# Sums of squares one row later, pool sums in other portions, x load ahead of the y store

**Profiler page.** One profiled execution on the slowest core, in us unless ns is written; L12 is line 12 of the kernel. 1 busy time (PEld: TensorE's weight loads), 2 busy tenths in 40 slices (PEclk: granted clock), 3 DMA queues, 4 the chain that ended last, 5 costly groups with the idle time before them and its releaser, 6 DMA issues.

```text
span 2753.3 us, 45005 instructions; the slowest of 8 cores (2740.9 to 2753.3 us)
## 1 busy us (share of the span) xinstructions
PE 2501.2 (91%) x16668; PEld 1566.7 (57%) x16668; DVE 848.0 (31%) x1788; ACT 614.0 (22%) x1474; POOL 196.1 (7%) x375
## 2 busy tenths in 40 slices
PE   4999986699999997999999998657999999969997
PEld 2556552356666665666556665234666666636665
DVE  2221535432132214321322144553221322243213
ACT  3111126121111113212221113612111211122111
POOL 0001100000000000000000110000000000000000
PEclk9999996899999999999999998579999999979999
DMA  9444430134434441344564454012443444413442
GB/s 207 82 68 67 64 52 1 31 55 75 79 55 85 73 74 32 56 77 76 116 121 72 73 84 71 1 16 39 77 71 61 77 70 69 66 28 61 66 74 66
DMA packets 72405, 184.96 MB, mean 67 GB/s; under 512 B 9376, under 2 KB 24032, under 8 KB 72160
## 3 DMA queue, kind: packets, MB, share of 16 engines
q0 software_dynamic: 53424, 157.18, 35.9%
q1 hardware_dynamic: 18768, 24.90, 3.6%
HBM read 329.25 MB, written 11.99 MB: 124 GB/s over the span
## 4 chain that ended last, share of the span: by engine, by line
PE 81%; DVE 8%; ACT 5%; issue 3%; DMA 3%; DVEq 0%; ACTq 0%; SPq 0%
PE ps_gupair L359 66%; PE ps_bk L359 15%; DMA sb_xs<-xin 2%; ACT sb_reg L407 2%; ACT sb_sqr L407 2%; DVE sb_st L822 1%; DVE sb_hT L380 1%; DVE sb_rp L380 1%; DVE sb_xs L380 1%; DVE sb_xs L375 1%; DVE sb_ovl L375 1%; DVE sb_reg L388 0%; DVE sb_rp L388 0%; DMA y_main<-sb_reg 0%; DVE sb_reg L380 0%
## 5 line engine op out<-in xcount | busy, mean ns | idle before, releaser
L359 PE MATMUL ps_gupair<-sb_hT,sb_wring 128*128 128x384 bf16 (+4 forms) x9504 | 1477.6, 318 | 25.9 <-DVE sb_ovl L375 21.4
L359 PEld LDWEIGHTS ps_gupair<-sb_hT,sb_wring 128*128 128x128 bf16 x9504 | 930.3, 98 | 561.4 <-issue 47.7
L375 DVE TENSOR_TENSOR sb_ovl<-sb_rp,ps_gupair 128x384 bf16<-128x384 f32 (+5 forms) x580 | 304.8, 526 | 1027.6 <-PE ps_gupair L359 1002.5
L407 ACT ACTIVATE sb_rp<-ps_gupair 128x384 f32<-128x384 f32 (+4 forms) x528 | 247.9, 470 | 999.4 <-PE ps_gupair L359 999.2
L359 PE MATMUL ps_gupair<-sb_ovl,sb_wring 128*128 128x384 bf16 (+4 forms) x2304 | 391.1, 319 | 7.0 <-DVE sb_ovl L375 3.7
L359 PE MATMUL ps_bk<-sb_ovl,sb_wring 128*128 128x384 bf16 (+4 forms) x2304 | 388.3, 318 | 0.0
L407 ACT ACTIVATE sb_sqr<-sb_xs 128x384 bf16<-128x384 f32 (+4 forms) x336 | 164.7, 501 | 828.3 <-DVE sb_xs L380 556.4
L359 PEld LDWEIGHTS ps_gupair<-sb_ovl,sb_wring 128*128 128x128 bf16 x2304 | 216.9, 98 | 120.4 <-issue 9.8
L359 PEld LDWEIGHTS ps_bk<-sb_ovl,sb_wring 128*128 128x128 bf16 x2304 | 218.1, 98 | 115.3 <-issue 1.3
L327 POOL DMA_DIRECT2D sb_wring<-wgu x176 | 93.0, 530 | 1648.0 <-PE ps_gupair L359 1441.6
L359 PE MATMUL ps_bk<-sb_onesD,sb_sqr 128*128 128x1 bf16 (+2 forms) x984 | 76.8, 166 | 118.3 <-ACT sb_sqr L407 116.5
(11 more groups left out here) (102 smaller groups left out, 764.4 us busy)
## 6 DMA issues: line engine op xcount, KB each, us to landing
sb_wring<-wgu POOLq DMA_DIRECT2D x176, 512.0 KB, 6.2
sb_wring<-wd POOLq DMA_DIRECT2D x128, 352.0 KB, 5.3
sb_wring<-wmi POOLq DMA_DIRECT2D x46, 256.0 KB, 5.2
y_main<-sb_reg SPq DMA_DIRECT2D x4, 1536.0 KB, 13.8
sb_xs<-xin SPq DMA_DIRECT2D x3, 1536.0 KB, 41.3
sb_wring<-wmo POOLq DMA_DIRECT2D x16, 256.0 KB, 4.6
y_main<-sb_reg SPq DMA_DIRECT2D x2, 1024.0 KB, 7.7
sb_xs<-xin SPq DMA_DIRECT2D x4, 400.0 KB, 18.0
```

Of the source, the lines that this page charges most:

```text
L359: OP("pe", lambda e: e.matmul(out.ap, lhsT=lhsT.ap, rhs=rhs.ap, start=start, stop=stop), [lhsT, rhs], [out])
L375: OP(eng, lambda e: e.tensor_tensor(out=out.ap, in0=a.ap, in1=b.ap, op=op), [a, b], [out])
L407: OP("act", lambda e: e.activation(out=out.ap, in_=in_.ap, func=func, **kw), rd, wr)
```

**Old kernel.**

- median of 3 runs: 2758.8 us (2757.05 to 3143.86)
- profiled execution, its own time: 2754.87 us
- its span on the slowest core: 2753.3 us (2740.9 to 2753.3)
- TensorE busy: 2501.2 us (91%)
- VectorE, ScalarE busy: 848.0 us (31%), 614.0 us (22%)
- share of TensorE on the chain that ended last: 81%
- mean of one h row on VectorE (128x384): 585 ns
- granted clock, 500–550 and 550–600 us: 0.97, 0.97
- granted clock, 1350–1400 us: 0.86
- granted clock, 1800–1850 and 1850–1900 us: 0.80, 0.90
- granted clock, 2400–2450 and 2450–2500 us: 0.81, 0.85

**Task.**

```
def rmsnorm(x, g):
    return x * rsqrt(mean(x * x) + 1e-6) * g
def swiglu(x, wg, wu, wd):
    return (silu(x @ wg) * (x @ wu)) @ wd
# layer 0                                    # layer 1
x = x + 0.5 * swiglu(rmsnorm(x, g0), ...)    x = x + 0.5 * swiglu(rmsnorm(x, g3), ...)
h = rmsnorm(x, g1)                           h = rmsnorm(x, g4)
x = x + concat(attention(h), B*conv3(C*hc)) @ w_out
                                             x = x + scale * per_group_linear(causal_mean(h, 2|4|8|16) - h)
x = x + 0.5 * swiglu(rmsnorm(x, g2), ...)    x = x + 0.5 * swiglu(rmsnorm(x, g5), ...)
y = rmsnorm(x, final_gain)
```

**Patch.**

`flush` can keep the newest rows: in `rows_out` each half row now flushes all but one pending row, and the rest of a sub-block is flushed, with `stat`, at the end of the first row of the next; `rb` and the h (or output) rows follow `jr` rows on, up to five in each `pop`. `tail_hooks` moves by half a step in the same way. In the pool stage the flush stands after the pool matmuls of a step instead of after its z rows, and the pops after its five steps take 0, 1, 5, 8 and 3 entries instead of 6 each. The x load of the second group is issued before the y store of the sub-block instead of after it.

```diff
@@ -463,14 +463,15 @@
                 def blocks(self, s):
                     return [(b, r0, min(128, s.n - r0)) for b, r0 in enumerate(range(0, s.n, 128))]
 
-                def flush(self):
-                    for (k, s, sl) in self.pend:
+                def flush(self, keep=0):
+                    n = len(self.pend) - keep
+                    for (k, s, sl) in self.pend[:max(n, 0)]:
                         bl = self.blocks(s)
                         for (b, r0, nr) in (bl if k < KC - 1 else bl[::-1]):
                             mm(self.nb[s.idx](slice(b, b + 1), p=(0, nr)), sqr(sl, slice(r0, r0 + nr)), onesD(),
                                k == 0 and b == 0, k == KC - 1 and b == 0)
                         held[sl] = False
-                    self.pend = []
+                    self.pend = self.pend[max(n, 0):]
 
                 def stat(self, s):
                     bl = self.blocks(s)
@@ -535,14 +536,14 @@
 
             def tail_hooks(norm):
 
-                def mid(q):
+                def one(q):
                     norm.flush()
                     norm.stat(norm.subs[2])
 
-                def end(q):
+                def two(q):
                     norm.rb(norm.subs[2])
                     q.q += norm.hs(norm.subs[2])
-                return {(0, 0): ((mid,), (end,))}
+                return {(0, 0): ((), (one,)), (0, 1): ((two,), ())}
 
             def fresh(norm, i):
 
@@ -566,7 +567,7 @@
                     q.q += norm.hs(s)
                 return (one, two, three, four)
 
-            def rows_out(subs, nsubs, ms, get, free, pe, add, nxt, hs, beside=None):
+            def rows_out(subs, nsubs, ms, get, free, pe, add, nxt, hs, beside=None, jr=1):
 
 
                 n0, n1 = ms
@@ -576,7 +577,7 @@
                     y = y_bank()
 
                     def half():
-                        nxt.flush()
+                        nxt.flush(1)
                         if mid:
                             mid()
                     pe(m, w, s, y, half)
@@ -600,15 +601,15 @@
                             ws[m] = get(m)
                         mid = end = None
                         if i > 0 and j == 0:
-                            p = nsubs[i - 1]
-                            mid = lambda p=p: nxt.stat(p)
-
-                            def end(p=p):
+                            def end(p=nsubs[i - 1]):
+                                nxt.flush()
+                                nxt.stat(p)
+                        if i > 0 and j == jr:
+                            def mid(p=nsubs[i - 1]):
                                 nxt.rb(p)
                                 q.q += hs(p)
                         one(m, ws[m], s, ns, mid, end)
-                        if i > 0:
-                            q.pop(-(-8 // n1) + 1)
+                        q.pop(5)
                         if i == len(subs) - 1:
                             free(ws[m])
                 q.pop()
@@ -788,7 +789,7 @@
                 def add(m, s, y):
                     tt(X(s, m), y(slice(0, s.n)), X(s, m), ALU.add)
 
-                rows_out(msubs, msubs, (4, 4), lambda m: w1024(wmo[m]), wfree, out, add, nxt, nxt.hs)
+                rows_out(msubs, msubs, (4, 4), lambda m: w1024(wmo[m]), wfree, out, add, nxt, nxt.hs, jr=2)
 
             def attention(g):
                 batches = []
@@ -996,13 +997,13 @@
                     for gi in range(5):
                         if gi < 4:
                             p_stage(gi)
-                            if gi == 1:
+                            if gi > 0:
                                 norm.flush()
                                 nxt.flush()
-                                if si == 0:
-                                    norm.stat(norm.subs[2])
-                                if si > 0:
-                                    nxt.stat(nxt.subs[si - 1])
+                            if gi == 1 and si == 0:
+                                norm.stat(norm.subs[2])
+                            if gi == 2 and si > 0:
+                                nxt.stat(nxt.subs[si - 1])
                             if gi == 2 and si == 0:
                                 norm.rb(norm.subs[2])
                                 q.q += norm.hs(norm.subs[2])
@@ -1014,9 +1015,7 @@
                                 q.q += nxt.hs(nxt.subs[si - 1])
                         if gi >= 1:
                             z_stage(gi - 1)
-                            if gi < 4:
-                                nxt.flush()
-                        q.pop(6)
+                        q.pop((0, 1, 5, 8, 3)[gi])
                     if si != 0:
                         q.pop()
                 wfree(wp)
@@ -1076,6 +1075,8 @@
                     out.append(lambda k=k: stt(yt(k, slice(0, s.n)), X(s, k), cs(C_GAIN + 6 * 8 + k), norm.r(s), ALU.mult, ALU.mult))
 
                 def store():
+                    if g.i == 0 and s.idx < 2:
+                        load_x(GROUPS[1], s.idx + 1, 4)
                     for (c0, c1, typ) in parts(g, s):
                         src = yt.ap[:, :, c0 - s.c0:c1 - s.c0]
                         if typ == 'p':
@@ -1083,8 +1084,6 @@
                             dma("sp", y_main[:, :, o:o + c1 - c0], src, [yt()], [], f"y{s.idx}", is_out=True)
                         else:
                             dma("sp", y_samp[:, :, :], src, [yt()], [], f"y{s.idx}", is_out=True)
-                    if g.i == 0 and s.idx < 2:
-                        load_x(GROUPS[1], s.idx + 1, 4)
                 out.append(store)
                 return out
 
```

**After the run.** The kernel now needs 3.0% less time.

The kernel after the change takes 2675.04 us (median of 4 runs, 2674.52 to 2676.63) against 2758.07 us before; the ratio is 0.970 with a 95% interval of 0.9681 to 0.9719, so it is 83.0 us faster. The profiled execution has a span of 2672.9 us on its slowest core (core 5), 80.4 us under the 2753.3 us of the slowest core before (core 0); traces are read on these cores where nothing else is said.

A forecast was written before the change was run, and what follows sets the result against it. The prediction took TensorE, busy 2501 of 2753 us, to set the end, with its waits for squares as what the change can touch. It summed 22 + 12 + 13 + 8 - 4 = 51 us, slightly discounted: 2712 us, range 2692 to 2738.

The forecast's parts named there:

- five stretches: Mixer output rows and pool stages of both groups, and the change of group: 79.1 us of TensorE's waits for squares.
- small discount: Whole kernel: the 51 us sum discounted slightly, as freed waits partly reappear.
- Mixer rows: Mixer's output rows: sums lagging one row give a square a whole row of matmuls; 22 of 30 us off.
- VectorE's bursts of five h rows: Mixer's output rows: the rest of the 30 us, beyond 22, comes back as waits for VectorE.
- What was counted as nothing: Stretches of low granted clock: may shorten a little with the idle time; nothing counted.
- The x load: Change of group: last x load, 26.04 us, lands about 8 us sooner ahead of the y store; 8 us off.
- The pool stages: Pool stages: sums move behind the next pool matmuls; 12 us off in the first group, 13 in the second.
- The detail: Second group's pool stage: h rows still ahead of an update in the second sub-block, estimated 9 us of VectorE, mostly TensorE's again.
- The end: Kernel's very end: output rows move one row back, last ones wait for an earlier y store; 4 us more.

**Why the prediction was too small.**

The forecast was 2712 us, 46 us faster, with a range of 2692 to 2738; the kernel takes 2675 us, 83 us faster. The direction and the places of the gain were right. **The step that failed is the price of a wait: the forecast added up TensorE's idle time in five stretches (51 us, with a loss at the end taken off and before a small discount), and put the change of its busy time at nothing.** TensorE's idle time fell by 55.7 us, near that sum; but the same 16668 matmuls also kept it busy 24.7 us less, which is the larger part of the missing 37 us. And the down projections of the feed-forwards, worth about 9 us alone, had no term at all.

**The main cause of the gain is that TensorE no longer stands before each sum of squares for a square that was only just begun.** In the mixer's output rows the square came 1.65 us after its row was done, and the sum stood half a row behind it, 0.65 us; so before the change nearly every row waited. With the one-row lag and the larger portions of h rows in those rows alone the kernel went from 2756.9 to 2722.4 us, 34.5 us. The pool stage's new order alone gave 21.9 us, the x load ahead of the y store alone 12.8 us, the lag in the feed-forwards' down rows alone 9.3 us. These make 78.5 of 83.0 us. The rest is not traced to a cause; it is of the size by which medians of one kernel differ (2758.1, 2756.9 and 2754.5 us for the kernel before in three sets of runs), and the mixer part and the pool part each lose some of their gain when alone, since the waits for squares at the change of group then grow (from 11.0 to 12.7 and 13.1 us in the mean of the cores).

- **Mixer rows, 22 us forecast, 34.5 us alone (39 us by the cuts of the whole change, that is by the same stretches of the two traces). The idle part was right, the rest was missing.** The prediction left 8 of the 30 us of waits to VectorE's bursts of five h rows. With the lag in these rows alone 7.3 us of waits for squares are left, and TensorE's idle time fell by 22.4 us in all. After the whole change 2.5 and 2.6 us are left in the two groups, and they do stand behind such bursts: in the first group VectorE takes five h rows (2.12 us from 545.32 on), then the addition, and the sum of that row waits 1.24 us at 548.72. What failed is that the waits were taken at their face value: TensorE's busy time fell by another 9.3 us. A wait that reads 0.83 us cost 1.00 us from the last matmul to the sum, since four matmuls are listed with 0.81 us and take 0.65 us when the next follows at once. The Trainium skill has this in "TensorE: Matmul & The Clock Gate", section "Step-by-step: what each phase is for": the drain of a matmul is hidden only under the next one. The trace agrees, with 0.16 to 0.17 us for a wait.
- **What was counted as nothing: busy time, 24.7 us.** The waits for squares went from 104 to 19; 85 times 0.17 us is an estimate of 14 us for drains that are hidden again. Most of the rest fits the granted clock: summed over the traces' records of it, TensorE was busy 184.0 us at the lower level (0.5, 1.2 of 2.4 GHz) before and 165.9 us after. Sixteen matmuls of 384 columns took 5.28 us at that level and 2.76 us at the full one, so 18.1 us less at half speed are an estimate of 9 us. It belongs mostly to the change of group: with the preceding down projection that stretch went from a granted clock of 0.93 to 1.00, and the same 795 matmuls from 107.9 to 101.7 us; and of the four parts alone only the x load's order lowered the busy time at the lower level (in the mean of the cores from 177.9 to 166.3 us; 178.1 to 179.5 with the others). What makes the clock fall is not shown: filling the wait of 7.65 us there with matmuls that nothing reads left the 16 matmuls after it as slow as they were (4.45 us, 4.41 us before).
- **The x load, 8 us forecast, 12.8 us alone.** The mechanism was right: with the order alone changed the load took 18.16 us of the chain instead of 26.04, the 8 us that were forecast. The rest is the second, smaller wait ahead of it and the matmuls after it, which now run at the full clock: the 795 matmuls of that stretch took 104.0 us instead of 107.9.
- **The pool stages, 25 us forecast, 26 us by the cuts and 21.9 us alone. The sum was right, in part by luck.** In the first group 12 us were forecast and 8.3 came: the waits for squares fell by 11.3 us, but those for ScalarE's copies and for VectorE's updates of x grew by 2.9 and 1.7 us. In the second 13 us were forecast and 18.0 came on the slowest cores (10.6 to 18.8 us core by core), 7.9 us of them busy time (303.14 to 295.24 us), which had no term. The detail was right: the sample sums still stand ahead of an update, now in the second sub-block, and TensorE waits 9.5 us there for a copy that ScalarE holds behind squares, which VectorE's sums and four h rows delay. The forecast had 9 us.
- **The end, 4 us lost forecast, 2.6 us lost by the cuts.** The size was about right by luck, for the reason was another. TensorE waits 3.52 us for a reciprocal that VectorE reaches only after eight output rows (4.28 us); the y store, which stood on the chain before, was not what it waited for. The last timeline rows of VectorE and TensorE after the change:

```profile
2654.42 4.28 DVE L380 SCALAR_TENSOR_TENSOR sb_reg<-sb_xs,sb_cst,ps_bk 128x384 f32<-128x384 f32 x8
...
2658.62 0.21 DVE L482 RECIPROCAL sb_rr<-sb_rt 128x2 f32<-128x2 f32 x2
...
2659.04 1.81 PE L359 MATMUL ps_bk<-sb_cst,sb_rr 128*128 128x128 f32 x6 [3.52 <-DVE sb_rr L482]
```

- **The feed-forwards' down rows, not in the sum at all, gave about 9 us.** Their listed waits are small: 1.5 us of waits for squares in 88.5 us of the first group's second feed-forward before the change. But there a sum behind half a row of 272 columns started 1.58 us after it, and 1.27 us after the change, where the waits view lists nothing. With the lag in the down rows alone TensorE's idle time stayed (252.3 us, 252.1 before) and its busy time fell by 9.7 us: a sum of idle time alone cannot see this part.

**What to carry to other kernels.**

When an engine's idle time is priced from a trace, compare the start-to-start time around a wait with that of the same instructions without one: each short wait here cost 0.17 us more than its row, and 85 of them made a term of their own. Losses too short for the waits view show only this way: a part whose idle time did not change still gave 9 us. A sum that depends on another engine's work should take the results of the row before when the work that stands between row and sum is shorter than the answer (here 0.65 us against 1.65). And a load that shares an issuing queue with a store should stand ahead of it when it needs less to be finished than the store does.

**What was not expected of the hardware.**

With the wait of 7.65 us at the change of group filled by 44 matmuls that nothing reads, TensorE ran these at a granted clock of 1.00, and in the 4 us from 1387 us on the clock fell to 0.64 all the same. Between them and the 16 matmuls behind (4.45 us) stood two groups of six one-column sums, at 1386.29 and 1387.51 us, with waits of 0.21 and 0.55 us. The changed kernel has nearly the same gap without a fall (timeline rows, then a stretch with its length, TensorE busy, granted clock, DMA share and GB/s):

```profile
1340.39 0.57 PE L359 MATMUL ps_bk<-sb_onesD,sb_sqr 128*128 128x1 bf16 x6
1341.64 0.67 PE L359 MATMUL ps_bk<-sb_onesD,sb_sqr 128*128 128x1 bf16 x6 [0.68 <-ACT sb_sqr L407]
1342.24 3.02 PE L359 MATMUL ps_gupair<-sb_hT,sb_wring 128*128 128x384 bf16 x16
...
1342.00:1346.00 4.00, 3.91 (x32) 1.00 1.05 354
```

The granted clock stayed at 1.00, and the 16 matmuls took 3.02 us. So the gap directly ahead does not by itself tell whether the clock falls (0.5 is 1.2 of 2.4 GHz); what else decides it is open.

The four issues of an x load took 17.22 us behind a y store and 4.61 us ahead of it (8.19 us with the order alone changed); the stores then took the time (14.91 us), and none of TensorE's waits in that stretch is put down to them.
